# Sixteen modulation chunks of an eight-core fp32 kernel moved from TensorE matmuls to VectorE multiply-adds

## What was changed

`LATE_GROUP` goes from 10 to 6, so that groups 6 to 9 (16 chunks, 8 MB) are multiplied on VectorE and TensorE keeps eight chunks after the first sixteen. VectorE does 3, 3, 2 and 2 of its steps among the taps of the four conv parts, 2 behind the centring, 2, 2, 2 behind the conv layer's output tiles, and 4, 5, 5 in place of 3, 3, 2 behind the pool layer's gate tiles. TensorE has two sums more, and sums and turns at other places (`LATE_AT`). The chunk loads of these groups move from SyncE's queue to GpSimd's, behind the spread of each conv part; early chunks get a ring of 4 in place of 5, in the memory of `gs_sb`; two of the tap matrices move into the memory of `sq`, so GpSimd builds them once the first norm has read its squares.

```diff
-    items = [("pick_h",), ("sk", 0), ("own_h",), ("sv", 0), ("late_sum", 3), ("sq", 0), ("late_turn", 8), ("split", 2), ("sq", 1), ("br", 0), ("scores", 0), ("late", 2)]
+    items = [("pick_h",), ("sk", 0), ("own_h",), ("sv", 0), ("late_sum", 5), ("sq", 0), ("late_turn", 8), ("split", 2), ("sq", 1), ("br", 0), ("scores", 0), ("late", 2)]
     fill = [("br", 1), ("br", 2), ("br", 3), ("rg", 0), ("rg", 1), ("rg", 2)]
         items += [("split", 2 * g + 3), ("late", 2), ("sk", g + 1), ("late", 2), ("after", g), fill[2 * g], ("attend", g)]
-        items += [("split", 2 * g + 4), ("late", 2), ("sv", g + 1), fill[2 * g + 1], ("late_sum", 4 + g), ("scores", g + 1), ("late_turn", 9 + g)]
+        items += [("split", 2 * g + 4), ("late", 2), ("sv", g + 1), fill[2 * g + 1], ("late_sum", 6 + g), ("scores", g + 1), ("late_turn", 9 + g)]
         items += [("late", 2)] if g < 2 else []
...
 CHUNK_RING = 3
-EARLY_RING = 5
+EARLY_RING = 4
...
-LATE_GROUP = 10
+LATE_GROUP = 6
 N_EARLY = MOD_CHUNKS * LATE_GROUP
 N_LATE = N_CHUNKS - N_EARLY
+
+
+LATE_IN = ((7, 10, 13), (7, 10, 13), (8, 11), (8, 11))
...
         mod_chunk = place("mod_chunk", v, CHUNK_RING * 2 * MOD_G, F32)[:, :].rearrange("p (s k c) -> p s k c", s=CHUNK_RING, k=2)
-        early_chunk = [mod_chunk[:, i] for i in range(CHUNK_RING)]
-        early_chunk += [place(f"early_chunk_{i}", var + (92 + 4 * i) * K, 2 * MOD_G, F32)[:, :].rearrange("p (k c) -> p k c", k=2)
-                        for i in range(EARLY_RING - CHUNK_RING)]
         csil = blocks(place("csil", v + 12 * K, KB * PAD_W, F32), PAD_W)
...
         first_chunk = [t[:, :].rearrange("p (s k c) -> p s k c", s=4, k=2) for t in (y_flat, gs_flat)]
+        early_chunk = [first_chunk[1][:, i] for i in range(EARLY_RING)]
         sa = blocks(place("sa", v1 + 32 * K, 2048, F32), T)
...
         assert quad_at[-1] + 512 * QUADS <= v
-        quad_at += [v + 16 * K, v + 18 * K, v1 + 48 * K + 4 * (N_OWN_CONST + TB * OWN + 8)]
+        quad_at += [v1 + 40 * K, v1 + 42 * K, v1 + 48 * K + 4 * (N_OWN_CONST + TB * OWN + 8)]
         quad = [place(f"quad_{k}", o, 128 * QUADS, F32)[:, :].rearrange("p (i g c) -> p i g c", i=QUADS, g=4) for k, o in enumerate(quad_at)]
...
                 slot = (c - N_FIRST) % EARLY_RING
-                if c >= N_FIRST + EARLY_RING:
-
-                    sp.wait_ge(mod_read, c - EARLY_RING + 1)
-                else:
-                    sp.wait_ge(mods_ready, FIRST_GROUPS)
+                sp.wait_ge(mod_read, c - EARLY_RING + 1)
                 sp.dma_start(early_chunk[slot], mod_stream[c // MOD_CHUNKS, c % MOD_CHUNKS]).then_inc(chunk_in[slot], 16)
...
             for k in range(KB):
+                if k == 5:
+
+                    pool.wait_ge(sq_used, KB)
                 dw = c_stage[:, C_QDW + 4 * QUADS * k:C_QDW + 4 * QUADS * (k + 1)].rearrange("p (i g) -> p i g", g=4)
...
+            late_loaded = [0]
+
+            def load_late(n):
+
+                for l in range(late_loaded[0], late_loaded[0] + n):
+                    c, slot = N_EARLY + l, (N_EARLY + l - N_FIRST) % CHUNK_RING
+                    if l >= CHUNK_RING:
+
+                        pool.wait_ge(late_step, l - CHUNK_RING + 1)
+                    pool.dma_start(mod_chunk[:, slot], mod_stream[c // MOD_CHUNKS, c % MOD_CHUNKS]).then_inc(late_in[slot], 16)
+                late_loaded[0] += n
+
             for j in range(4):
                 spread_y(j)
-
-            for c in range(N_EARLY, N_CHUNKS):
-                slot = (c - N_FIRST) % CHUNK_RING
-                if c >= N_EARLY + CHUNK_RING:
-
-                    pool.wait_ge(late_step, c - CHUNK_RING - N_EARLY + 1)
-                else:
-                    pool.wait_ge(mod_read, N_EARLY)
-                pool.dma_start(mod_chunk[:, slot], mod_stream[c // MOD_CHUNKS, c % MOD_CHUNKS]).then_inc(late_in[slot], 16)
+                if j == 0:
+                    load_late(CHUNK_RING)
+                load_late(len(LATE_IN[j]) if j < 3 else N_LATE - late_loaded[0])
...
                                   k == 0, k == KB - 1, (tile_done if h and m else half_ready) if k == KB - 1 else None)
+                        if h == 0 and m == 1 and u == 2:
+                            mod_turn(5)
                         if h == 1 and m == 0:
...
-            LATE_AT = {(N_POOL + 2, 1): (mod_turn, 6), (N_POOL + 5, 1): (late_sum, 1), (N_POOL + 7, 3): (late_sum, 2)}
+            LATE_AT = {(N_CONV + 8, 0): (late_sum, 0), (N_CONV_OUT + 2, 3): (late_sum, 1),
+                       (N_POOL + 3, 3): (late_sum, 2), (N_POOL + 5, 0): (mod_turn, 6), (N_POOL + 6, 1): (late_sum, 3), (N_POOL + 7, 3): (late_sum, 4)}
...
             for j in range(2, 5):
-                tile_lows_last(N_CONV + 2 * j, mod_quarter)
+                tile_lows_last(N_CONV + 2 * j, late_quarters(N_CONV + 2 * j, mod_quarter))
                 tile_lows_last(N_CONV + 2 * j + 1, mod_quarter, amid=(lambda: conv_taps(3)) if j == 4 else None)
...
             split_ready(N_POOL)
-            tile_by_halves(2, N_POOL, 0, lambda: late_sum(0), (None, tile_done))
+            tile_by_halves(2, N_POOL, 0, lambda: None, (None, tile_done))
             for i in range(1, 8):
...
-                        act.wait_ge(mod_read, N_EARLY)
+                        act.wait_ge(pe_taps_done, KB)
                 elif u == 0 and k >= SQ_RING:
...
+            def copy_set(i):
+
+                first, n = MOD_SETS[i]
+                act.wait_ge(mod_read, reads_of(first + n))
+                act.wait_ge(mod_summed, i)
+                nc.scalar.activation(mod_copy[:, :], at_ps[:, 3, 0:TILE_W], ACT.Copy).then_inc(mod_copied, 1)
+
+            def take_set(i):
+
+                first, n = MOD_SETS[i]
+                act.wait_ge(mod_summed, i + 1)
+                nc.scalar.activation(set_cols(mods, first, n), set_ps(n), ACT.Copy).then_inc(mods_ready, 1)
+
             def update_steps(n0, u):
...
                     split(n0 + j + 2, (n0 + j) % 2)
+                    if u == 2 and j == 2:
+                        copy_set(5)
                     for m in range(2):
                         squares(u, 2 * j + m, x_sb[:, 2 * j + m, :])
+                if u == 2:
+                    take_set(5)
                 log_table()
...
                 nc.scalar.activation(sa[:, 2:4, :], ps[:, (n + 1) % 2], ACT.Sigmoid).then_inc(sig_ready, 1)
-                if j in (1, 3):
-                    copy_set(4 + j // 2)
+                if j == 1:
+                    copy_set(4)
                 if j == 0:
...
-                if j in (1, 3):
-                    take_set(4 + j // 2)
+                if j == 1:
+                    take_set(4)
                 if j:
...
                     nc.scalar.activation(g_hi[:, 2 * j + m, :], pool_b[:, m, 0:T], ACT.Copy).then_inc(g_hi_ready, 1)
-                if j == 0:
-                    copy_set(6)
-                elif j == 2:
-                    take_set(6)
             for j in range(4):
                 done(n)
+                if j == 0:
+                    copy_set(6)
                 if j == 3:
...
                 split(n + 2, n % 2)
+                if j == 1:
+                    take_set(6)
                 if j == 3:
...
                     chunk = mod_chunk[:, i % CHUNK_RING].rearrange("p k c -> p (k c)")
-                    vec = csil[:, kb, PAD_C:PAD_C + 1] if p == 0 else c2_silu[:, kb:kb + 1]
+                    vec = csil[:, kb, PAD_C:PAD_C + 1] if LATE_GROUP + 2 * p < N_MOD_GROUPS // 2 else c2_silu[:, kb:kb + 1]
                     dve.wait_ge(late_in[i % CHUNK_RING], 16 * (l // CHUNK_RING) + 16)
...
                         split(n, n % 2)
+                    late(LATE_IN[j].count(t))
                     for m in range(2):
...
             split(N_CONV + 11, 1)
+            late(2)
             root_there(1)
...
             split(N_CONV_OUT + 1, (N_CONV_OUT + 1) % 2)
-            update_steps(N_CONV_OUT, 2, "conv", 0, (3, 3, 2))
+            update_steps(N_CONV_OUT, 2, "conv", 0, (2, 2, 2))
...
                     split(n + 2, n % 2)
-                late((3, 3, 2, 0)[j])
+                late((4, 5, 5, 0)[j])
             dve.wait_ge(gs_ready, 8)
```

More of the change, by code:

```diff
@@ L1401, in norm_by_halves @@
                     half_hi(k, 1)
[L1404 to L1415, removed]
             act.wait_ge(cols_in_s, 16)
```

## The computation

```python
# first block: layer 0 is a convolution mixer, layer 1 a pooling mixer
for i in range(2):
    sh, sc, gt = split(silu(c) @ w_mod[i] + b_mod[i], 3)      # 1024 x 3072 each
    h = rms(x, norm_g[i]) * (1 + sc) + sh
    if i == 0:                                                # conv mixer
        a, b, g = split(h @ cv_w_in, 3)
        y = depthwise_conv_31(a * sigmoid(b)) + cv_db
        o = (silu(layernorm(y)) * silu(g)) @ cv_w_out
    else:                                                     # pool mixer
        v, g = split(h @ pl_w_in, 2)
        pooled = window means of v over 2, 4, 8, 16 tokens, minus v
        o = (grouped(pooled @ w_grp) * pl_scale * silu(g)) @ pl_w_out
    x = x + gt * o
# second block: modulation of six parts, attention, retention, feed-forward
mod = silu(c_2) @ w_ada + b_ada                               # 1024 x 6144
...
```

## Baseline

| | us |
|---|---|
| time, median of 3 runs | 814.65 (813.93 to 814.89) |
| the profiled execution, its own time | 815.26 |
| its span on the slowest core | 813.5 (805.8 to 813.5 over the cores) |
| TensorE (PE) busy | 773.3 (95% of the span) |
| VectorE (DVE) busy | 442.5 (54%) |
| one VectorE step on a modulation chunk (`L1783`), 42 of them | 53.9, mean 1.28 |
| VectorE, low part of a weight tile (`L1707`), mean | 2.29 |
| ScalarE, high part of a weight tile (`L1307`), mean | 1.91 |
| modulation chunk on GpSimd's queue, from issue to landing, median | 7.2 |

### One profiled run, no edit

One profiled execution on the slowest core, in us unless ns is written; L12 is line 12 of the kernel. 1 busy time (PEld: TensorE's weight loads), 2 busy tenths in 40 slices (PEclk: granted clock), 3 DMA queues, 4 the chain that ended last, 5 costly groups with the idle time before them and its releaser, 6 DMA issues.

```text
span 813.5 us, 11682 instructions; the slowest of 8 cores (805.8 to 813.5 us)
## 1 busy us (share of the span) xinstructions
PE 773.3 (95%) x4968; PEld 583.5 (72%) x4968; DVE 442.5 (54%) x614; ACT 242.4 (30%) x332; POOL 73.1 (9%) x135
## 2 busy tenths in 40 slices
PE   2999999999999999999999899999999999989975
PEld 1576465665778888787899688888887787666643
DVE  2448595958786789866679454637245230220001
ACT  2425122132662542324235131313231013121101
POOL 4004042240001000110010011101000000000000
PEclk9999999999999999999999999999999999999999
DMA  8978886835127334684582998797755899999994
GB/s 268 318 252 249 273 223 222 246 105 196 52 95 243 128 121 139 211 261 150 168 272 83 317 313 290 263 309 248 253 199 196 297 315 327 326 339 340 339 334 149
DMA packets 36387, 191.82 MB, mean 236 GB/s; under 512 B 4720, under 2 KB 4976, under 8 KB 21104
## 3 DMA queue, kind: packets, MB, share of 16 engines
q1 hardware_dynamic: 24768, 151.82, 56.1%
q0 software_dynamic: 11136, 37.95, 15.5%
q10 hardware_dynamic: 432, 1.31, 0.4%
HBM read 182.21 MB, written 0.26 MB: 224 GB/s over the span
## 4 chain that ended last, share of the span: by engine, by line
PE 80%; DMA 7%; DVE 6%; ACT 4%; issue 2%; POOL 1%; SPq 0%; DVEq 0%; ACTq 0%
PE ps L1050 15%; PE ps L692 13%; PE ps L649 9%; PE ps L651 8%; PE ps L650 8%; PE ps L701 7%; DMA w_raw<-w_stream 4%; PE at_ps L931 3%; DMA spread<-ypad 2%; PE at_ps L789 2%; PE at_ps L1210 2%; ACT w_hi L1307 1%; PE at_ps L756 1%; PE at_ps L1142 1%; PE at_ps L1017 1%
## 5 line engine op out<-in xcount | busy, mean ns | idle before, releaser
L649 PE MATMUL ps<-h_hi,w_hi 128*128 128x512 f32 (+1 forms) x304 | 114.1, 375 | 2.7 <-DVE h_lo L1839 1.6
L651 PE MATMUL ps<-h_hi,w_lo 128*128 128x512 f32 (+1 forms) x304 | 110.1, 362 | 0.0
L650 PE MATMUL ps<-h_lo,w_hi 128*128 128x512 f32 (+1 forms) x304 | 109.9, 362 | 0.0
L692 PE MATMUL ps<-h_hi,w_hi 128*128 128x512 f32 x240 | 95.9, 399 | 0.0
L692 PE MATMUL ps<-h_lo,w_hi 128*128 128x512 f32 x240 | 93.7, 390 | 0.0
L1050 PE MATMUL ps<-w_raw,h_own 128*64 128x256 f32 x736 | 84.1, 382 | 1.1 <-DVE h_own L2112 0.8
L1918 DVE SCALAR_TENSOR_TENSOR y_sb<-ypad,cols,y_sb 128x512 f32<-128x512 f32 x112 | 75.3, 749 | 0.4 <-ACT y_sb L1453 0.4
L1707 DVE TENSOR_TENSOR w_lo<-w_raw,w_hi 128x2048 fp32r<-128x2048 f32 x28 | 64.1, 2290 | 19.8 <-ACT w_hi L1307 19.8
L1050 PEld LDWEIGHTS ps<-w_raw,h_own 128*64 128x64 f32 x736 | 51.9, 137 | 27.9 <-issue 3.1
L649 PEld LDWEIGHTS ps<-h_hi,w_hi 128*128 128x128 f32 x304 | 57.4, 189 | 16.1 <-issue 5.4
L1783 DVE SCALAR_TENSOR_TENSOR mod_acc<-mod_chunk,c_silu,mod_acc 128x1024 f32<-128x1024 f32 x42 | 53.9, 1282 | 26.0 <-DMA mod_chunk<-mod_stream 24.5
(11 more groups left out here) (272 smaller groups left out, 1214.0 us busy)
## 6 DMA issues: line engine op xcount, KB each, us to landing
w_raw<-w_stream SPq DMA_DIRECT2D x119, 1024.0 KB, 11.1
mod_chunk<-mod_stream POOLq DMA_DIRECT2D x56, 512.0 KB, 7.2
spread<-ypad POOLq DMA_DIRECT2D x64, 131.0 KB, 6.9
mod_chunk<-mod_stream SPq DMA_DIRECT2D x15, 512.0 KB, 8.3
early_chunk<-mod_stream SPq DMA_DIRECT2D x9, 512.0 KB, 8.9
y_sb<-mod_stream SPq DMA_DIRECT2D x8, 512.0 KB, 9.9
gs_sb<-mod_stream SPq DMA_DIRECT2D x8, 512.0 KB, 13.8
w_raw<-w_stream SPq DMA_DIRECT2D x6, 512.0 KB, 15.2
```

The costliest lines, as they stand in the source:

```text
L649: nc.tensor.matmul(out_ap, a_hi, b_hi, start=start, stop=False, skip_group_check=True)
L650: nc.tensor.matmul(out_ap, a_hi, b_lo, start=False, stop=False, skip_group_check=True)
L651: last = nc.tensor.matmul(out_ap, a_lo, b_hi, start=False, stop=stop, skip_group_check=True)
L692: nc.tensor.matmul(ps[:, bank, m, :], w_hi[:, slot, k, c], part[:, k, :], start=k == 0 and part is src_hi, stop=False, skip_group_check=True)
```

## Forecast, written ahead of the run

It took TensorE to carry the path in the conv and pool stages, with VectorE waiting for it. Terms: -12.8 - 1.5 + 1.6 (two added sums) + 2 + 8.6 = -2.1 us, so 812.5 us, range 807 to 818.

## Measured

Slower: a run takes 1.6% more time than it did.

The changed kernel takes 826.8 us (median of 4 runs, 826.4 to 828.0) against 814.4 us: 1.0155 times the time before, 95% interval 1.0137 to 1.0172, so 12.4 us slower. The prediction said 812.5 us, range 807 to 818.

What follows compares the result with a forecast made beforehand.

Steps and rivals of the forecast that it cites:

- What the chunks cost on TensorE: Conv and pool stages: each chunk taken off TensorE saves 0.8 us, the sixteen together 12.8 us.
- the 11 us by which the kernel was to be ahead there: End of the conv layer: the changed kernel is about 11 us ahead; the pool stage then returns most of it.
- The wait for the first spread, 1.5 us: Conv layer: about 1.5 us of TensorE's waiting for the first spread may go, with fewer loads in its way.
- VectorE sets the pace at the last conv part, 2 us: Last conv part: VectorE, with added steps and no waiting before, sets the pace, so 2 us of the gain is taken back.
- one such wait for each of parts 0 to 2, 5.7 us: Conv parts 0 to 2: VectorE waited some 5.7 us for TensorE's taps before the change.
- The steps were priced at 1.3 us each: VectorE gets sixteen steps of about 1.3 us earlier than before.
- The waits at the three sums: Pool stage: sums hold TensorE 2.2 us (pool part 2's steps), 2.4 us (gate tile 6) and 4 us (last sum).
- their forecast of 8.6 us: Pool stage: the three waits of TensorE at sums, 2.2, 2.4 and 4 us, together add 8.6 us.

## Afterwards

### Why the prediction was wrong

The prediction gave 812.5 us, a gain of 2 us; the change costs 12.4 us (826.8 against 814.4 us). The main cause is that TensorE, which from the conv layer on had hardly stopped, now stops four times for steps that VectorE has not done yet: 7.5 us in the conv layer and 2.3, 4.4 and 5.4 us at three sums in the pool layer, 19.7 us together, with stretches at half clock behind the long ones. The moved chunks give back about 12 us. When the first three chunks were loaded ahead of the first spread and two of the sums were asked for a quarter of a tile later, with nothing else changed, the kernel took 811.2 us against 812.0 (ratio 0.9995), so that the loss was gone. With only an eighth of each of the fourteen chunks behind the gate tiles loaded as well, which leaves four groups of modulation not rightly computed, it took 806.7 us (ratio 0.9925).

**What the chunks cost on TensorE: right.** It was said that a chunk costs 0.8 us, the sixteen 12.8 us. With the first chunks there in time, TensorE went from the taps of part 1 to those of part 2 in 29.0 us (121.10 to 150.09) against 35.0 before, 0.75 us for each of eight chunks, and from the first taps to the statistics behind the conv layer in 107.0 to 107.1 us against 119.0 on every core. These 12.0 us are near the 11 us by which the kernel was to be ahead there.

**The wait for the first spread, 1.5 us: not shown.** It was to go. Before the change only the two slowest cores had it (1.1 and 1.5 us); with the first chunks loaded early four cores waited there, 0.3 to 2.0 us. It belongs to the core and the execution more than to the change.

**VectorE sets the pace at the last conv part, 2 us: wrong.** With the first chunks loaded early, the way from the taps of part 3 to the sums of the conv layer took 8.0 us (178.97 to 187.00), as before (192.42 to 200.45). The ten steps fit into the time in which VectorE had waited for TensorE's taps. The forecast counted one such wait for each of parts 0 to 2, 5.7 us; the trace before has two for each, together 9.3, 8.4 and 8.6 us, and 0.9 us in part 3.

**The step that failed first, the first chunk in the conv layer: left out.** The steps were priced at 1.3 us each, as if their data lay ready. The first is wanted at 77 us, and its chunk was issued at 75.3 us behind sixteen spreads, in a stretch (67 to 100 us) in which the DMA engines had been busy to 0.97 before the change. VectorE waited 14.2 us, TensorE 7.5 us for the next spread, which came late by it, and its clock then was 0.50 from 128 to 132 us. The stretch between the taps of parts 1 and 2 shows that price: 31.7 us (128.22 to 159.89) against 29.0 without the wait, 2.7 us. Together 10.2 us, near the 9.6 us by which the conv layer ended earlier with those chunks loaded ahead of the first spread; of the whole time that edit took off 6.8 us (ratio 1.0155 to 1.0072). Of the rest, 1.6 us came back behind the first sum of the pool layer, where the clock fell in the slowest core of that run and not in that of the changed kernel, and 0.5 at the last sum, with a wait of 7.2 us for 5.4. The Trainium skill, "DMA: Bandwidth & Descriptors", section "Two DMAs through the same engine are not ordered", says that descriptors within one queue of an engine start in order; the trace agrees: the chunk was issued at 75.3 us, and its first packet began at 84.4, when all but 20 of the 512 packets of the spreads ahead of it had begun. How much the busy engines added is open.

**The waits at the three sums: right in kind, short in size.** Forecast were 2.2, 2.4 and 4 us; they came to 2.28, 4.41 and 5.44. The second was worked out from VectorE's own work alone, but the last of the four steps behind the first gate tile waited 4.4 us for its chunk, and the two steps behind it ended 2.0 us later than VectorE's work alone would have it. With an eighth of each chunk loaded that sum waited 2.69 us, close to the forecast, and the last one 3.24 instead of 5.44, and the kernel took 820.9 us (ratio 1.0090). So of the loss about 5 us come from the size of the loads. When the first two of these sums were asked for a quarter of a tile later, some 7 us went (ratio 1.0011 to 0.9925) with small chunks and 6.3 us (1.0072 to 0.9995) with whole ones, the first chunks being loaded early in both.

**The clock: left out.** TensorE's granted clock had been 1.00 in these stages, and the sum had no term for its fall. Behind the waits of 7.5, 4.4 and 5.4 us it was 0.50. The pool stage took 18.0 us more, 12.1 of them waits and 0.8 the added sum, which leaves 5.1 us that go with the low clock. When extra matmuls filled the two longest waits, the clock stayed full behind both on five of the eight cores. From the last sum to the next norm these took 60.4 us, against 62.2 to 62.9 with the low clock, and on a core that no longer waited at either sum the whole way from the sum behind pool tile 3 to that norm took 113.9 us against 119.3 with the clock low behind all three sums. On the slowest core the next sum came no earlier (25.3 us against 25.4), since its steps were later still, so that the kernel's time did not change (826.8 us). The Trainium skill, "TensorE: Matmul & The Clock Gate", Part 1, says "the default state is throttled, and activity releases the throttle"; the 0.50 behind the waits and the 1.00 where matmuls filled them agree.

Of the 14.5 us between forecast and result, the conv layer's wait and the excess of the three sums over their forecast of 8.6 us are 11.0 us, and the low clock is 7.8 (2.7 and 5.1). The 2 us held back for VectorE were not needed, and some came back later.

**What came back later.** The kernel was 14.9 us behind at the norm after the pool layer and 11.8 at the end. Of the 3.1 us, 1.1 are shorter waits for the last weights (7.2 us for 8.3), and 1.6 fewer busy microseconds of TensorE at a mean clock of 1.00 against 0.99 there. These two slowest cores are not alike in that stretch: over the eight cores the median way from that norm to the end is shorter by 1.9 us only. Why was not tried.

### What to carry to other kernels

When work moves to an idle engine, price the arrival of its data and the point at which its result is asked for, not only its busy time: here the steps themselves showed no cost on the path in the conv layer, and loading the first chunks earlier and asking for two sums a quarter of a tile later brought 13 us back. An engine that carries the path and never stopped may have its clock to lose as well, so a forecast wait of 2 us or more gets a second term, here 1.6 to 2 us for each drop. Adding work to keep the clock up helps only where no other wait takes up the gain. Compare the steps in a row with the buffers: three buffers and five steps in a row mean a wait for the fourth.

### What the runs showed of the hardware that was not expected

- Refilling a buffer takes far less than in proportion to its size. With 64 KB to load it took 4.9 us from the end of the step that freed the buffer to the start of the step on its new content; with whole chunks of 512 KB it took 7.1 us (371.86, where the first of three steps ends, to 378.92). With an eighth of the bytes the refill still took two thirds of the time.
- A short wait can cost the clock too, and does not always, in one and the same run. Behind the wait of 2.3 us at the sum behind pool tile 3 of the changed kernel the granted clock of the next 4 us was 0.57 to 0.66 on five cores and 1.00 on three (cores 1, 2 and 7). With the first chunks early and small chunks behind the gate tiles, the way from this sum to the next, with the same waits on every core, took 31.2 us on the five cores that kept the clock and 32.8 to 32.9 us on the three that lost it: 1.6 us for one drop.
